# Splitting the recurrence's exponential into two ScalarE instructions in a hybrid decoder block

**Profiler page.** One profiled execution on the slowest core, in us unless ns is written; L12 is line 12 of the kernel. 1 busy time (PEld: TensorE's weight loads), 2 busy tenths in 40 slices (PEclk: granted clock), 3 DMA queues, 4 the chain that ended last, 5 costly groups with the idle time before them and its releaser, 6 DMA issues.

```text
span 1963.6 us, 45538 instructions; the slowest of 8 cores (1956.3 to 1963.6 us)
## 1 busy us (share of the span) xinstructions
PE 1803.8 (92%) x15424; PEld 1147.0 (58%) x15424; DVE 1078.3 (55%) x2572; ACT 1025.8 (52%) x1996; POOL 464.9 (24%) x661
## 2 busy tenths in 40 slices
PE   3768999998999989999999998999999999999999
PEld 2446766767767767777677675444444444444444
DVE  2556867768768678678587674111154433443111
ACT  4776867877778778777687784111133111111000
POOL 3232322322322223223123223322231111110000
PEclk8888999999999999999999998999999999999999
DMA  9322403403313224033033126424286776430333
GB/s 223 110 65 41 84 2 62 63 6 71 50 20 73 34 37 82 8 56 69 4 72 51 18 67 97 43 23 43 22 224 176 87 80 67 44 33 10 109 109 106
DMA packets 199743, 129.69 MB, mean 66 GB/s; under 512 B 143872, under 2 KB 181856, under 8 KB 199520
## 3 DMA queue, kind: packets, MB, share of 16 engines
q0 software_dynamic: 143984, 42.48, 21.4%
q1 hardware_dynamic: 55536, 84.30, 15.0%
HBM read 152.19 MB, written 17.02 MB: 86 GB/s over the span
## 4 chain that ended last, share of the span: by engine, by line
PE 70%; issue 7%; ACT 7%; DVE 7%; DMA 6%; POOL 2%; DVEq 0%; SPq 0%; ACTq 0%; POOLq 0%
PE ps L1368 8%; PE ps L1373 8%; PE ps L1392 8%; PE ps L449 5%; PE ps L474 4%; PE ps L596 4%; PE ps L650 4%; PE ps L536 3%; PE ps L1191 3%; PE ps L1195 3%; PE ps L1204 3%; PE ps L1199 3%; DMA arena<-w_in 2%; PE ps L455 2%; PE ps L674 2%
## 5 line engine op out<-in xcount | busy, mean ns | idle before, releaser
L726 ACT ACTIVATE arena<-ps 128x512 bf16<-128x512 f32 (+1 forms) x560 | 311.5, 595 | 54.1 <-PE ps L509 31.1
L875 DVE TENSOR_TENSOR arena<-arena 128x512 bf16<-128x512 bf16 x480 | 213.8, 465 | 24.6 <-DMA arena<-mask_d 13.4
L536 PE MATMUL ps<-arena 128*128 128x129 bf16 x2240 | 218.4, 221 | 0.8 <-DVE arena L875 0.8
L1402 ACT ACTIVATE arena<-ps 128x512 f32<-128x512 f32 x88 | 52.4, 597 | 247.8 <-PE ps L1368 247.8
L501 PE MATMUL ps<-arena 128*128 128x256 bf16 x576 | 156.5, 272 | 26.0 <-DVE attT L890 8.7
L536 PEld LDWEIGHTS ps<-arena 128*128 128x128 bf16 x2240 | 167.6, 98 | 16.0 <-issue 1.4
L1064 POOL TENSOR_SCALAR arena<-arena 128x128 bf16<-128x128 f32 x256 | 107.6, 437 | 285.0 <-DVE arena L951 241.9
L1368 PE MATMUL ps<-hT,arena 128*128 128x512 bf16 x704 | 167.5, 381 | 3.3 <-DVE ohgT L1413 3.3
L1373 PE MATMUL ps<-hT,arena 128*128 128x512 bf16 x704 | 166.9, 380 | 0.0
L1069 POOL TENSOR_TENSOR arena<-arena 128x512 f32<-128x512 f32 x64 | 98.8, 1544 | 235.9 <-DVE arena L970 229.8
L596 PE MATMUL ps<-hT,arena 128*128 128x512 bf16 x512 | 149.3, 389 | 2.1 <-ACT hT L708 1.4
(11 more groups left out here) (188 smaller groups left out, 3495.2 us busy)
## 6 DMA issues: line engine op xcount, KB each, us to landing
arena<-mask_d SPq DMA_DIRECT2D x240, 128.0 KB, 3.0
arena<-w_in POOLq DMA_DIRECT2D x72, 256.0 KB, 7.0
attT<-x_seq SPq DMA_DIRECT2D x16, 512.0 KB, 4.2
ohgT<-x_seq SPq DMA_DIRECT2D x16, 512.0 KB, 5.2
hT<-x_seq SPq DMA_DIRECT2D x16, 512.0 KB, 9.9
out<-hT SPq DMA_DIRECT2D x16, 512.0 KB, 8.6
hT<-out SPq DMA_DIRECT2D x32, 256.0 KB, 3.2
out<-hT SPq DMA_DIRECT2D x32, 256.0 KB, 2.5
```

The source lines that it names most:

```text
L536: mm = pe.matmul(O[:, qi * 130:qi * 130 + 129], P[:, c:c + 128], Vaug[:, 2 * n + r_, 0:129], start=(n == 0 and r_ == 0 and qi == 0), stop= ...
L726: act.activation(out=PT[u % 6][:, 0:w], in_=PS[RB[("u", u)]][:, 0:w], func=AF.Exp).then_inc(S["a_exp"], 1)
L875: dve.tensor_tensor(out=P, in0=P, in1=mask_in[:, c % NCHUNK, i % 2, :].unsqueeze(1).broadcast_to([128, 2, 256]), op=ALU.mult).then_inc(S[" ...
```

**Old kernel.**

| what | value |
|---|---|
| median of 3 runs | 1972.81 us (1972.04 to 1972.81) |
| the profiled execution: its own time | 1965.15 us |
| its span on the slowest core | 1963.6 us |
| TensorE busy (matmuls), share of the span | 1803.8 us, 92% |
| VectorE busy | 1078.3 us, 55% |
| ScalarE busy | 1025.8 us, 52% |
| GpSimd busy | 464.9 us, 24% |
| share of TensorE in the chain that ended last | 70% |

**Reference program.**

```python
    def step(state, inp):
        q_, k_, v_, lf_ = inp
        b = jnp.cumsum(lf_, axis=2)
        o_inter = jnp.einsum('bhtk,bhkv->bhtv', q_ * jnp.exp(b), state)
        diff = b[:, :, :, None, :] - b[:, :, None, :, :]
        decay = jnp.exp(jnp.where(causal[:, :, None], diff, -jnp.inf))
        attn = jnp.einsum('bhtk,bhsk,bhtsk->bhts', q_, k_, decay)
        o = o_inter + jnp.einsum('bhts,bhsv->bhtv', attn, v_)
        b_last = b[:, :, -1:, :]
        k_dec = k_ * jnp.exp(b_last - b)
        new_state = (jnp.exp(b_last[:, :, 0, :])[..., None] * state
                     + jnp.einsum('bhsk,bhsv->bhkv', k_dec, v_))
        return new_state, o
```

**Change tried.** The exponential of a group becomes two ScalarE instructions. The first takes columns 0 to 511, which the transposes read, at place 17 (`T_EX - 1`), and signals a new semaphore `h_exd`; it waits for three of the five writes of `st_t`. The second takes columns 512 to 1279 at place 18, where the whole one was. The transposes (`T_KD`) go from place 20 to 19 and wait for `h_exd`; the copy of the transposes on VectorE (`T_KM`) goes from place 21 to 20. The cost table moves with `T_KD`.

```diff
-T_KD = 20
+T_KD = 19
...
-T_KM = 21
+T_KM = 20
...
         k = grp(j, s_, T_KD)
         if k >= 0:
-            pe.wait_ge(S["h_ex"], k + 1)
+            pe.wait_ge(S["h_exd"], k + 1)
             if k >= 1:
                 pe.wait_ge(S["h_m1"], k)
             for i in range(4):
...
+        k = grp(j, s_, T_EX - 1)
+        if k >= 0:
+            act.wait_ge(S["h_st"], 5 * k + 3)
+            act.activation(out=EX[:, 0:512], in_=st_t[:, 0:512], func=AF.Exp).then_inc(S["h_exd"], 1)
         k = grp(j, s_, T_EX)
         if k >= 0:
             act.wait_ge(S["h_st"], 5 * k + 5)
-            act.activation(out=EX, in_=st_t, func=AF.Exp).then_inc(S["h_ex"], 1)
+            act.activation(out=EX[:, 512:1280], in_=st_t[:, 512:1280], func=AF.Exp).then_inc(S["h_ex"], 1)
```

More of the change, by code:

```diff
@@ L103 @@
     "c_in const d_mm d_o f_aT f_g f_sg f_th f_u fd_in0 fd_in1 g0_in0 g0_in1 g1_in0 g1_in1 gB_in g_gm g_m0 "
[L104 to L110, removed]
+    "g_mT g_mm g_mtr g_sel g_top gq h_A h_AT h_L1 h_L2 h_S h_Sb h_b h_const h_eu h_ex h_exd h_kd h_kdm "
+    "h_m1 h_nk h_ns h_o h_oh h_qe h_qg h_rl h_rs h_s1 h_s2 h_s3 h_sg h_sm h_sn h_sq h_st h_te h_v h_vt "
+    "h_z h_zl km kmf kq_ln kq_mm kq_ones kq_out kq_rs kq_sq m_ma m_mb m_mg m_mm m_th mk_out n_hT n_rstd "
+    "n_sq n_tr n_var n_xn o_hT o_mm o_rstd o_sq o_tr o_var o_x1 o_xn v_mm v_out wf_in wg2_in wi_in wk_in "
+    "wo_in wq2_in wq_in wv_in fg_in0 fg_in1 fg_in2 fg_in3 fu_in0 fu_in1 fu_in2 fu_in3 mk_in0 mk_in1 "
+    "mk_in2 mk_in3 mk_in4 mk_in5 o_st0 o_st1 x1_st0 x1_st1 x1_st2 x1r_in0 x1r_in1 x_in0 x_in1 x_in2 x_in3 "
+    "x_in4 x_in5 x_in6 x_in7 xres_in0 xres_in1 xres_in2 "
 ).split()
```

**Predicted.** The prediction took TensorE to bound the main stage, with some 80 us of idle time to win from. Its terms, -14 - 4 + 3 + 4, summed to about -11 us: 1962 us, range 1951 to 1974.

**Effect.** Run time went up by 0.94%.

The changed kernel takes 1990.24 us (median) against 1972.42 us of the kernel before measured beside it: ratio 1.0094, 95% interval 1.0074 to 1.0114. It is slower by 18 to 19 us. The range of the prediction ended at 1974 us. Ratios and their intervals leave out executions in which the cores of one die ran at a lower granted clock; the one profile in which that happened (the run with the normalisation a slot earlier) is read on the other die, cores 4 to 7.

The account below looks back on a forecast made before the run.

Parts of the forecast that it names:

- TensorE sets the pace in the main stage, and only its idle time can be won: Main stage, 180 to 1210 us: TensorE busy 950 of 1030 us, ScalarE 783; winnable is part of some 80 us idle.
- The pair of instructions costs ScalarE 14 us, of which it has room: Split exponential on ScalarE: 1.47 us a pair, 0.22 us more, 14 us over 64 groups, with room for 247 us.
- Exponential and transposes both go one slot ahead, so their distance stays, and 12 to 15 of the 17 us go: Transposes' wait for the exponential, 17.0 us: input ready about 0.62 us sooner, mean wait 0.61 us, 12 to 15 us go.
- The copy comes earlier, and 4 of 6 us of the scores' wait go: Scores' wait for the copy of the transposes, 6.0 us: copy a slot earlier, scores stay, some 4 us go.
- The transposes one slot behind the normalisation: 3 us: Transposes' wait for the normalisation on VectorE (0.48 us), 1.1 us before: standing one slot behind it is given 3 us.
- The forecast's strongest counter-case: Transposes wait for the normalisation in most of 64 groups: 26 us against 18 won, about 1981 us; slower given 0.13.
- Moved attention items and ScalarE's extra work may give back 4 us: Other waits in the main stage: ScalarE's extra work and the moved attention items may give back 4 us.
- The sum: All terms in the main stage: -14 - 4 + 3 + 4 = about -11 us, predicted time 1962 us.

**Why the prediction was wrong.**

The forecast was a gain of 11 us; the kernel lost 18 to 19 us, 0.94% [0.74%, 1.14%].

**The main cause.** The change consists of a split that pays and of a move that costs more. With the split alone the kernel took 0.9976 of the time before. The move of the transposes by one slot, with the booking of their cost in the table that places the attention items, turns that into 1.0094. The booking reorders the kernel: put at slot 19 instead of slot 0, it lets the attention run one item ahead of the recurrence in 489 of the table's 1,320 places. At some of them the three ScalarE instructions of a projection's item come ahead of the square for the output norm, and TensorE waits 12.4 us for the square where it waited 0.6 us. Added to the split with the transposes left in their old place, the booking alone brought the ratio from 0.9976 to 1.0066, with that wait as the only one that grew by much. In the changed kernel with the normalisation on VectorE already a slot earlier (1.0069 [1.0038, 1.0101]), placing the matmul that waits for the square a slot later, and nothing else, brought the ratio to 0.9997 [0.9970, 1.0025] and that wait to 6.3 us. The booking is not the only way to the loss: with the transposes moved and the booking left at slot 0, the kernel was about as slow (1.0085), by a wait for the exponential instead.

Point by point:

- *TensorE sets the pace in the main stage, and only its idle time can be won.* Right: TensorE's busy time in the stage changed little (965.5 to 969.0 us, means of the eight cores), and over eight kernels the time followed TensorE's idle time in that stage (82 us in the fastest, 102 us in the slowest).
- *The pair of instructions costs ScalarE 14 us, of which it has room.* The room was right, the size was not. By their medians the halves take 0.63 and 0.86 us against 1.26 us for the whole, which is 0.23 us more; but the recorded times overlap. ScalarE's busy time rose by 2.7 us in all (1025.7 to 1028.4, means of the eight cores).
- *Exponential and transposes both go one slot ahead, so their distance stays, and 12 to 15 of the 17 us go.* This step failed. The distance in slots stayed, but slots aren't time. TensorE's cover between the two is whatever attention item falls there, 1.89 us for a projection, and the move shifts the transposes past it. With the move and the booking left at slot 0 the wait rose to 23.5 us; with the change as it is, it fell by 8.7 us, to 8.3. With the transposes left where they were it fell to 2.1 us, and the kernel was faster, if only by 0.24%, since some 12 of the 15 us came back in later waits: the move wasn't needed for the gain and took it away.
- *The copy comes earlier, and 4 of 6 us of the scores' wait go.* Right in size: that wait vanished, and 1.7 us for the product with the queries came in its place.
- *The transposes one slot behind the normalisation: 3 us.* The mechanism was right, the term mis-sized: this wait went from 1.1 to 10.5 us. The forecast's strongest counter-case was this wait at 26 us. It is not what decides the time: with the normalisation a slot earlier the wait fell to 1.6 us, the main stage stayed at 1065 us (1050 before the change), and the time showed no clear gain.
- *Moved attention items and ScalarE's extra work may give back 4 us.* This step failed too, and it is the term that decided: the moved items alone put 11.8 us on the wait for the square (0.6 to 12.4 us). The forecast named them but did not work out the table. One booking in a running sum can shift entries in every later period, not only at the slot that it names.
- *The sum.* The terms don't add up in this kernel. Beside the split, the booking alone costs 0.9% (0.9976 to 1.0066) and the move without the booking 1.1% (0.9976 to 1.0085); both together cost 1.2%, not 2.0%. Without the booking the move lets the transposes run into the exponential (23.5 us); with it a projection covers that wait, and another one opens at the square.

The Trainium skill, Perfetto Trace Analysis, section Optimizing Scalar/DVE Operations, says that where ScalarE isn't saturated but causes bubbles on other engines, breaking up instructions may let work be completed sooner. The run with the split alone agrees: the bubble at the transposes went from 17.0 to 2.1 us and the ratio was 0.9976.

What stays open: of the normalisation a slot earlier the time shows no clear gain (1.0069 against 1.0094), and the later sums weren't run without it. The 0.7% that the later sums gave back, some 14 us, is more than the 6 us by which their own wait fell, so neither the whole of the 1% nor the part of the stage's growth that isn't idle time is assigned to one wait.

**What to carry to other kernels.**

In a kernel whose engines each run one interleaved order, a constant that feeds a cost table is a change of the order itself: work out which entries move before pricing anything else. Count the distance between a producer and its consumer in the work that lies between them on the waiting engine, not in slots; a step that is moved past a long item loses its cover. When an instruction is split so that its first part is ready sooner, leave the consumer where it is first: here that alone was faster, and each of the two moves that came with it cost about 1% when made alone.

**What the runs showed of the hardware.**

A split ScalarE instruction costs less than the recorded durations say. With the transposes moved and the booking left at slot 0, the first half of one exponential started at 436.94 us with 0.61 us recorded; the second half follows in the same timeline (core 2):

```profile
437.45 0.83 ACT L796 ACTIVATE arena<-arena 128x768 bf16<-128x768 f32 x1
```

It starts 0.51 us after the first, 0.10 us before that one's recorded end, so the pair took 1.34 us from start to end, 0.09 us more than the 1.25 us of the whole exponential. With the split alone, ScalarE's busy time over the 64 groups was 2.8 us more than before (1025.7 to 1028.5, means of the eight cores), 0.04 us for each split, where the durations gave 0.23 us. The Trainium skill, Perfetto Trace Analysis, section Optimizing Scalar/DVE Operations, says that the profiled latency of a ScalarE instruction holds a fixed part that overlaps with the next instruction; the trace agrees, with these numbers.
